# RWKV scan: joint products of b and k with q and r, another order of emptying, and six row sums moved

## The edit

b and k are multiplied with q and r at once (NR = N and RB, BR = BT and RK): one product of 128 columns in place of two of 64, into two neighbouring banks, with one mask of both. `q` and `r` share a buffer for it. The jobs are placed beside other levels. Where the lanes of a step differ in length, they alternate one by one until the shorter ends. VectorE and ScalarE empty U, X and Z of a level first, then the other jobs of it. The scan takes 31 row sums in place of 37, one behind the last job of a level; the first residual stage takes 14 in place of 8.

```diff
-MOD_SCAN, MOD_ROUTE, MOD_EVEN = 21, 29, 40
+MOD_SCAN, MOD_ROUTE, MOD_EVEN = 15, 29, 40
...
-            steps = [([("NZ", 0, 0, 0)], [("A", 0, 0, 0)]), ([], [("N", 0, 0, 0)])]
+            steps = [([("NZ", 0, 0, 0)], [("A", 0, 0, 0)]), ([], [("NR", 0, 0, 0)])]
             for j in range(N_STEP):
                 last, more = j > 0, j + 1 < N_STEP
-                beside_u = {1: ("BT", j, 0, 0), 2: ("v_tok", j, 0, 0), 3: ("b_tok", j, 0, 0), 4: ("k_tok", j, 0, 0), 5: ("RK", j, 0, 0)}
                 for l in range(1, TOP + 1):
-                    steps.append(([("U", j, 0, l), ("U", j, 1, l)], [beside_u[l]]))
+                    beside_u = {1: [("A", j + 1, 0, 0)] if more else [], 3: [("y", j - 1, 0, 0)] if last else [],
+                                4: [("BR", j, 0, 0)], 5: [("NR", j + 1, 0, 0)] if more else []}.get(l, [])
+                    steps.append(([("U", j, 0, l), ("U", j, 1, l)], beside_u))
                     if l < TOP:
                         steps += [([("X", j, d, l)], [("Z", j, d, l)]) for d in range(2)]
                     else:
-                        steps += [([("NZ", j + 1, 0, 0)], [("N", j + 1, 0, 0)])] if more else []
                         steps.append(([], [("Z", j, 0, l), ("Z", j, 1, l)]))
                     if l == 1:
-                        steps.append(([("sa", j - 1, 0, 0)] if last else [], [("RB", j, 0, 0)]))
+                        steps.append(([("sa", j - 1, 0, 0)] if last else [], [("v_tok", j, 0, 0)]))
                     elif l == 2:
-                        steps += [([], [("S", j - 1, 0, 0)])] if last else []
-                    elif l == 3:
-                        steps.append(([("rhs", j, 0, 0)], [("y", j - 1, 0, 0)] if last else []))
+                        steps.append(([("NZ", j + 1, 0, 0)] if more else [], [("S", j - 1, 0, 0)] if last else []))
                     elif l == 4:
-                        steps += [([], [("A", j + 1, 0, 0)])] if more else []
-            steps += [([(name, N_STEP - 1, 0, 0)], []) for name in ("sa",)] + [([], [("y", N_STEP - 1, 0, 0)])]
+                        steps.append(([("rhs", j, 0, 0)], [("b_tok", j, 0, 0), ("k_tok", j, 0, 0)]))
+            steps += [([("sa", N_STEP - 1, 0, 0)], []), ([], [("y", N_STEP - 1, 0, 0)])]
...
-                spots = [((k + 0.5) / len(lane), which, x) for which, lane in enumerate((a, b)) for k, x in enumerate(lane)]
-                turns.append([x for _, _, x in sorted(spots, key=lambda spot: spot[:2])])
+                turns.append([x for k in range(max(len(a), len(b))) for x in a[k:k + 1] + b[k:k + 1]])
...
-            def beside(job):
-                name, j, d, l = job
-                return int(name == "Z" and d == 1 and (j < N_STEP - 1 or l < 3))
...
+            emptied = sorted(jobs, key=lambda job: (level_of[job], job[0] not in ("U", "X", "Z"), number[job]))
+            last_of_level = {level_of[job]: job for job in emptied if not by_act(job)}
+            beside = [job for here, job in sorted(last_of_level.items()) if 0 < here][:len(side)]
...
+                            if name in ("NR", "BR"):
+                                to = ps[r, bank_of[job] + h // CT, 2 * C * (h % CT):2 * C * (h % CT + 1)]
+                                return mm(to, (bt if name == "NR" else kt)[r, w, c, at], qr[r, :, w, c, at], start=True, stop=True)
...
+                            elif name in ("NR", "BR"):
+                                ins = tt((NR if name == "NR" else BR)[:, :, :], two_banks(job), bcast(masks["strict_incl"], BLK), ALU.mult)
...
-        SIDE_AT = [(0, 1), (1, 2), (2, 3), (3, 4), (4, 5), (5, 6), (6, 8)]
+        SIDE_AT = {8: [(0, 1), (1, 2), (2, 3), (3, 4), (4, 5), (5, 6), (6, 8)], 14: [(2 * m, 2 * m + 2) for m in range(7)]}
...
-                    M.load(sp, 2, 5)
+                    M.load(sp, 2, 3 + len(M.jobs) // 4)
```

More of the change, by code:

```diff
@@ L878, in rwkv_scan @@
             qt, rt, kt, bt, tot, v_back = (bufs[n] for n in ("q", "r", "k", "b", "tot", "v_back"))
-            X2, Z2, N2, RB2, RK2, S2, vt2, diag2 = (bufs[n] for n in ("X", "Z", "N", "RB", "RK", "S", "v_tok", "diag"))
-            U, BT, rhs, sa, b_tok, k_tok = (bufs[n] for n in ("U", "BT", "rhs", "sa", "b_tok", "k_tok"))
-            same, strict, incl = masks["same64"], masks["strict64"], masks["incl64"]
+            X2, Z2, NR2, S2, vt2, diag2 = (bufs[n] for n in ("X", "Z", "NR", "S", "v_tok", "diag"))
+            qr, U, BR, rhs, sa, b_tok, k_tok = (bufs[n] for n in ("qr", "U", "BR", "rhs", "sa", "b_tok", "k_tok"))
+            same = masks["same64"]
             first, first_t = masks["level0"], masks["level0_t"]
@@ L901, in rwkv_scan @@
                     else:
-                        steps += [([("NZ", j + 1, 0, 0)], [("N", j + 1, 0, 0)])] if more else []
                         steps.append(([], [("Z", j, 0, l), ("Z", j, 1, l)]))
                     if l == 1:
-                        steps.append(([("sa", j - 1, 0, 0)] if last else [], [("RB", j, 0, 0)]))
+                        steps.append(([("sa", j - 1, 0, 0)] if last else [], [("v_tok", j, 0, 0)]))
                     elif l == 2:
-                        steps += [([], [("S", j - 1, 0, 0)])] if last else []
-                    elif l == 3:
-                        steps.append(([("rhs", j, 0, 0)], [("y", j - 1, 0, 0)] if last else []))
+                        steps.append(([("NZ", j + 1, 0, 0)] if more else [], [("S", j - 1, 0, 0)] if last else []))
                     elif l == 4:
-                        steps += [([], [("A", j + 1, 0, 0)])] if more else []
-            steps += [([(name, N_STEP - 1, 0, 0)], []) for name in ("sa",)] + [([], [("y", N_STEP - 1, 0, 0)])]
+                        steps.append(([("rhs", j, 0, 0)], [("b_tok", j, 0, 0), ("k_tok", j, 0, 0)]))
+            steps += [([("sa", N_STEP - 1, 0, 0)], []), ([], [("y", N_STEP - 1, 0, 0)])]
             jobs = [job for turned, straight in steps for job in turned + straight]
             number = {job: i for i, job in enumerate(jobs)}
+            bank_of, held, earlier_in = {}, {}, {}
+            spot = 0
+            for job in jobs:
+                wide = 2 if job[0] in ("NR", "BR") else 1
+                spot += wide == 2 and spot % 8 == 7
+                bank_of[job] = spot % 8
+                earlier_in[job] = [held[b] for b in range(spot % 8, spot % 8 + wide) if b in held]
+                held.update({b: job for b in range(spot % 8, spot % 8 + wide)})
+                spot += wide
             def heads(job):
@@ L931, in rwkv_scan @@
                         pe_at[x[0]] = len(pe_at) + 1
-            def beside(job):
-                name, j, d, l = job
-                return int(name == "Z" and d == 1 and (j < N_STEP - 1 or l < 3))
             def by_act(job):
                 return job[0] in ("b_tok", "k_tok", "v_tok", "rhs", "sa") or job[0] == "y" and job[1] < N_STEP // 2
+            level_of, here = {}, 0
+            for turned, straight in steps:
+                here += any(job[0] == "U" for job in turned)
+                level_of.update({job: here for job in turned + straight})
+            emptied = sorted(jobs, key=lambda job: (level_of[job], job[0] not in ("U", "X", "Z"), number[job]))
+            last_of_level = {level_of[job]: job for job in emptied if not by_act(job)}
+            beside = [job for here, job in sorted(last_of_level.items()) if 0 < here][:len(side)]
             done_at = {}
             n_by = [0, 0]
-            for job in jobs:
+            for job in emptied:
                 w = int(by_act(job))
@@ L970, in needs @@
                             name, j, d, l = job
-                            if number[job] >= 8:
-                                after(*jobs[number[job] - 8])
+                            for before in earlier_in[job]:
+                                after(*before)
                             if name in ("b_tok", "k_tok"):
@@ L976, in needs @@
                                 after("A", j, 0, 0)
-                                after("N", j, 0, 0)
+                                after("NR", j, 0, 0)
                             elif name == "U":
@@ L985, in needs @@
                             elif name == "rhs":
-                                after("BT", j, 0, 0)
+                                after("BR", j, 0, 0)
                                 after("v_tok", j, 0, 0)
@@ L995, in needs @@
                             elif name == "y":
-                                after("RB", j, 0, 0)
-                                after("RK", j, 0, 0)
+                                after("NR", j, 0, 0)
+                                after("BR", j, 0, 0)
                                 after("sa", j, 0, 0)
@@ L1006, in head @@
                             name, j, d, l = job
-                            bank = ps[:, number[job] % 8, :]
+                            bank = ps[:, bank_of[job], :]
                             at = slice(j * C, (j + 1) * C)
```

(67 more changed lines are left out.)

## The computation

```python
def step(s, inp):
    r_t, w_t, k_t, v_t, kk_t, b_t = inp
    sa = jnp.einsum('dbhvk,dbhk->dbhv', s, -kk_t)
    s = s * w_t[..., None, :] + sa[..., None] * b_t[..., None, :] + v_t[..., None] * k_t[..., None, :]
    return s, jnp.einsum('dbhvk,dbhk->dbhv', s, r_t)
...
x = x + mix @ w_out[l]
x = x + hier_moe(rmsnorm(x, ln2_w[l]), ...)
```

```python
m = jax.nn.silu(cvec) @ w_mod[:, :n_chunks * D_MODEL] + b_mod[:n_chunks * D_MODEL]
```

## Where the time went without the edit

| what | before |
|---|---|
| time, median of 3 runs | 2748.15 us (2746.48 to 2753.38) |
| profiled execution | 2747.29 us, span 2745.3 us |
| TensorE busy | 2361.0 us (86%) |
| VectorE busy | 1275.2 us (46%) |
| ScalarE busy | 576.6 us (21%) |
| mean DMA rate | 265 GB/s |

### One profiled run, no edit

One profiled execution on the slowest core, in us unless ns is written; L12 is line 12 of the kernel. 1 busy time (PEld: TensorE's weight loads), 2 busy tenths in 40 slices (PEclk: granted clock), 3 DMA queues, 4 the chain that ended last, 5 costly groups with the idle time before them and its releaser, 6 DMA issues. The chain is left out here.

```text
span 2745.3 us, 42228 instructions
## 1 busy us (share of the span) xinstructions
PE 2361.0 (86%) x18512; PEld 1395.8 (51%) x18512; DVE 1275.2 (46%) x2123; ACT 576.6 (21%) x840; POOL 136.8 (5%) x99
## 2 busy tenths in 40 slices
PE   8977577777999999899777799898889779989897
PEld 6865466755444444487245634343337464434343
DVE  6878756565333333587766612212138740222113
ACT  4335110023111110263402310000022431001001
POOL 0000000022000000000110300000000030000000
PEclk9988788888999999999788899999999789999999
DMA  7560333154999999642012699999972248999997
GB/s 229 175 232 13 95 88 88 48 218 167 427 422 421 417 418 407 259 127 89 7 46 78 239 368 426 427 427 428 427 265 77 88 189 345 427 426 427 428 427 281
DMA packets 132644, 727.08 MB, mean 265 GB/s; under 512 B 12550, under 2 KB 66054, under 8 KB 97479
## 3 DMA queue, kind: packets, MB, share of 16 engines
q1 hardware_dynamic: 102952, 693.83, 62.9%
q10 hardware_dynamic: 29536, 30.93, 3.4%
HBM read 722.63 MB, written 2.10 MB: 264 GB/s over the span
## 5 line engine op out<-in xcount | busy, mean ns | idle before, releaser
L2160 PE MATMUL ps<-s_ring,s_c_XG 128*64 128x512 f32 x2016 | 457.3, 601 | 35.4 <-DMA s_ring<-in_exp_w 30.4
L2160 PEld LDWEIGHTS ps<-s_ring,s_c_XG 128*64 128x64 f32 x2016 | 151.5, 138 | 312.1 <-issue 294.9
L2263 PE MATMUL ps<-s_ring,s_c_hidT 128*64 128x512 f32 x1024 | 236.5, 616 | 29.7 <-DMA s_ring<-in_exp_w 17.4
L2088 DVE SCALAR_TENSOR_TENSOR s_xT<-ps,s_mod_l,s_xT 128x512 f32<-128x512 f32 x128 | 87.2, 744 | 322.6 <-PE ps L2077 322.6
L2160 PE MATMUL ps<-s_ring,s_m_XG 128*64 128x512 f32 x1024 | 226.2, 594 | 0.0
L2263 PEld LDWEIGHTS ps<-s_ring,s_c_hidT 128*64 128x64 f32 x1024 | 77.9, 141 | 176.5 <-issue 169.4
L2160 PEld LDWEIGHTS ps<-s_ring,s_m_XG 128*64 128x64 f32 x1024 | 72.0, 137 | 139.1 <-issue 138.0
L2391 DVE SCALAR_TENSOR_TENSOR s_c_Y_lo<-ps,s_c_w_slot,s_c_Y_hi 128x512 fp32r<-128x512 f32 x32 | 22.7, 747 | 228.9 <-ACT s_c_Y_hi L2334 228.9
L374 PE MATMUL ps<-s_src_part,s_w_hi_at 128*128 128x512 f32 x384 | 126.0, 410 | 0.6 <-DVE s_src_part L1636 0.6
L2086 DVE TENSOR_TENSOR s_xT<-ps,s_xT 128x512 f32<-128x512 f32 x128 | 80.5, 682 | 94.7 <-PE ps L2077 93.2
L2263 PE MATMUL ps<-s_ring,s_m_hidT 128*64 128x512 f32 x512 | 113.6, 595 | 0.3 <-ACT s_m_hidT L2325 0.3
(11 more groups left out here) (639 smaller groups left out, 4365.1 us busy)
## 6 DMA issues: line engine op xcount, KB each, us to landing
s_ring<-in_exp_w SPq DMA_DIRECT2D x174, 2048.0 KB, 17.3
s_ring<-in_moe_w_gate SPq DMA_DIRECT2D x32, 2048.0 KB, 13.0
s_ring<-in_moe_w_up SPq DMA_DIRECT2D x32, 2048.0 KB, 13.9
s_ring<-in_moe_w_down SPq DMA_DIRECT2D x32, 2048.0 KB, 13.3
s_mod_w_at<-in_vectors SPq DMA_DIRECT2D x64, 512.0 KB, 3.6
s_mod_w<-in_vectors SPq DMA_DIRECT2D x48, 512.0 KB, 4.6
s_ring<-in_exp_w SPq DMA_DIRECT2D x32, 512.0 KB, 8.4
s_ring<-in_exp_w SPq DMA_DIRECT2D x16, 1024.0 KB, 14.6
```

The source lines that it names most:

```text
L2088: ins = nc.vector.scalar_tensor_tensor(xT[:, d, :], ps[:, bank, :], out_gate(d), xT[:, d, :], ALU.mult, ALU.add)
L2160: last = nc.tensor.matmul(ps[x * SLOTS:(x + 1) * SLOTS, bank + fh, :], XG[:, k, c0:c0 + SLOTS], columns(w[x], at), start=(k == 0), stop=(k ...
L2263: last = nc.tensor.matmul(ps[rows, DOWN + half, :], hidT[:, f, rows], columns(w[x], at), start=(f == 0), stop=(f == nj - 1))
```

## Timing with the edit

The edit hardly moved the run time (+0.46%).

The kernel after the change takes 2764.82 us (median of 10 runs, 2757.8 to 2771.38) against 2752.88 us for the kernel before, run beside it: the ratio is 1.0046, 95% interval 1.003 to 1.0061. That is 12.7 us slower by the ratio, where 12 us faster was forecast, and outside the range of 2720 to 2752 us.

A forecast was written before the change was run, and what follows sets the result against it. It took TensorE's product count and VectorE's hand-back time to bound the scan. Terms -5 - 4 + 4 - 6 + 1 gave -10 us, with the broken-up stretch -12 us: 2736 us, range 2720 to 2752.

The forecast's parts named there:

- the sums cost the residual stage 0 to 2 us: Residual stage: six added row sums cost VectorE 10 us against 13.9 us of waits, moving the end 0 to 2 us.
- leaving the scan, the six sums give back 6 us: Scan: six row sums of 1.22 us leave, 7.3 us of VectorE time, of which perhaps 6 us is felt.
- the joint products save 5 us: Scan, TensorE: 64 fewer passes a step, half given back for double width, leave about 0.7 us a step, 5 us.
- breaking up the stretch in which rhs and y fill TensorE and VectorE stands still gives 2 us: Scan: y moves beside level 3's U products, ending a 7.2 us VectorE standstill; the sum goes from -10 to -12 us.
- the new order of emptying gives 4 us and takes 4 us: Scan, VectorE: U, X, Z before wide masks saves 4 us; NR emptied last, just before U, costs 4 us.
- three gains in the scan: Scan: fewer products 5 us, VectorE serving U, X and Z first 4 us, and the broken-up stretch.
- The prediction's case for a slower kernel: Late emptying of NR and wide banks stalls TensorE 2 us a step, sums delay residual tiles: about 2760 us; slower 0.16.

## Review

### Why the prediction was wrong

**The main cause.** The six row sums moved into the first residual stage made the kernel slower, because VectorE waits for their tiles in the middle of its residual work. Moved alone, with the old scan, they gave a ratio of 1.0046 (1.0032 to 1.006), as the full change did. With the sums put back and the new scan kept the ratio was 0.9991 (0.9976 to 1.0006). With everything in place and only the loads of the tiles issued ahead of the 2 MB loads of expert weights it was 0.9975 (0.9955 to 0.9994), and the stage went from 73.8 back to 57.5 us.

The kernel missed the forecast by about 25 us. The order of those loads is worth 19.5 us of it by the ratios (1.0046 against 0.9975), and the emptying order in the scan, which gave back most of what the new scan would have gained, 8.5 us. The two remedies weren't run together, so they needn't add up.

**Step that failed: the sums cost the residual stage 0 to 2 us.** The prediction set 10 us of extra work on VectorE against 13.9 us of its waits for TensorE, found room, and took 1 us. The stage got 16.1 us longer. The work does fit: with the loads ahead VectorE spent as long on the sums (19.8 us against 19.5) and the stage took 57.5 us. What doesn't fit is the arrival. VectorE took its operations in program order: a sum waited 11.75 us for its tile, started at 610.38 us, and the third residual tile followed only at 613.04 us. The third tile was due about 17 us after its issue in the kernel before as well, behind three loads of 2 MB, and VectorE already waited 7.7 us for such tiles there. That wait stood in the same row as the cost of a sum, and it wasn't used. With two sums per residual tile, VectorE got to the late tile one residual tile sooner (a wait of 11.75 us), its weight split was late (39.7 us into the stage instead of 32.7), the next group of loads hung on that split (a wait of 9.26 us), and TensorE lost 11.9 us at its scores, the products with the router's weights.

The Trainium skill, page "DMA: Bandwidth & Descriptors", section "Queues, rings and completion order", says that an issuing engine such as SyncE has one row of rings, and that each DMA engine takes the descriptors of a ring in ring order. By that rule a small load stands behind the large ones ahead of it, and the trace agrees: the same 512 KB took 3.4 us at best and 19.1 us behind 6 MB. No run here tells this from a plain sharing of the DMA engines.

**Forecast: leaving the scan, the six sums give back 6 us.** Not shown. The old scan without them was 3.3 us shorter (241.4 against 244.7 us), one execution of each, and two executions of one and the same scan differed by 5.6 us. The new scan with the six sums moved and their loads ahead took 2746.23 us (a ratio of 0.9955 to 0.9994), with them back in the scan 2749.65 us (0.9976 to 1.0006), and these intervals overlap.

**Forecast: the joint products save 5 us.** Not seen. From 300 to 540 us TensorE was busy for 177.45 us before (7680 recorded passes) and 184.24 us after (7078): 23.1 ns a pass became 26.0 ns:

```profile
300.00:540.00 240.00, 177.45 (x7680) 168.59 (x7680) 142.62 (x372) 27.16 (x49) 14.00 (x14) 0.85 0.29 84
300.00:540.00 240.00, 184.24 (x7078) 175.87 (x7078) 137.21 (x342) 23.86 (x46) 14.86 (x14) 0.83 0.24 72
```

So TensorE was busy for longer with fewer passes. The forecast took over the price per pass and gave back half of the saving for the width, but a joint pass, twice as wide, took 285 to 288 ns from start to end against 236 to 267 ns for the single ones before, and the jobs beside it changed too. How much of that is the width, how much the other pairing of jobs and how much the clock was not separated.

**Forecast: breaking up the stretch in which rhs and y fill TensorE and VectorE stands still gives 2 us.** The stretch is broken up: VectorE's longest waits for a U product within the steps were 7.21 and 6.15 us before and are 4.60 us at most after. What that was worth wasn't separated.

**Forecast: the new order of emptying gives 4 us and takes 4 us.** The stall was seen but undersized, and half of it was missed. The mask of NR (the joint product of b) was counted; that of BR (the joint product of k), which holds up rhs in the same way, was not. TensorE's waits for these masks went from 7.4 to 26.7 us. In two kernels with the new scan and all 37 sums in it, emptying the two masks first in place of last brought the waits from 27.9 to 4.3 us and made the kernel 0.31 per cent (0.996 against 0.9991) or 8.5 us faster. So the scan's gain was there, about 11 us against before, and the late emptying gave most of it back. The forecast's three gains in the scan (5, 4 and 2 us) add up to the same 11 us, but they weren't run apart, so this confirms none of them; it may be luck.

**The prediction's case for a slower kernel** named both mechanisms, stalls of 2 us a step on the late masks and delayed residual tiles, with 2760 us, and gave a slower kernel a chance of 0.16. Both came about. The stalls grew by 2.4 us a step and cost the scan its gain; the delayed residual tiles alone made the kernel slower than before.

### What to carry to other kernels

Before work that needs a load is moved to a stage with a slack engine, read when the load lands, not only whether the engine has time: here the wait of one sum was passed on to every operation behind it in VectorE's order. Issue the small, early-needed tiles ahead of large prefetches on the same queue; here that turned a loss of 12.7 us into a gain of about 7 us. Let the order of emptying follow the consumer: a result that the next job waits for goes ahead of results that are needed later, even if it is the wide one; in this scan that was worth 8.5 us.

### What the runs showed of the hardware that wasn't expected

A row sum in the residual stage took 1.22 us in some places and 2.3 us in others, in the kernel before too. The three slow ones there lie under an operation of GpSimd. Timelines of GpSimd and of VectorE in the kernel before:

```profile
595.16 2.87 POOL L1579 TENSOR_TENSOR s_route_total<-s_route_total,s_route_sq 128x512 f32<-128x512 f32 x1 [17.80 <-ACT s_route_sq L1556]
```

```profile
594.59 2.29 DVE L352 TENSOR_TENSOR s_w_lo_at<-s_w_raw_at,s_w_hi_at 128x2048 fp32r<-128x2048 f32 x1 [0.79 <-ACT s_w_hi_at L337]
596.80 2.31 DVE L436 CUSTOM_DVE_ANT_0 s_mod_w_at<-s_mod_w_at,s_mod_silu_at 128x1024 f32<-128x1024 f32 x1
```

GpSimd's operation ends at 598.03 and the sum at 599.11, 1.08 us later, which is about the length of an undisturbed sum; the other two slow sums also end 1.07 and 1.08 us behind theirs. The GpSimd operation itself took 2.87 us here and 1.30 us where nothing met it; its end lies 1.15 us behind that of VectorE's weight split (596.88). The Trainium skill, page "SBUF — State Buffer", section "SBUF: two separate sides", calls the ports that VectorE and GpSimd share an exclusive lock, held for a whole instruction by whichever started first, where VectorE's operation has two inputs in SBUF and GpSimd's reads SBUF. The end times agree with that, as if split, GpSimd's operation and sum had run one after the other; no run here isolated it.
